# Turning the last stage's rows: through DRAM and VectorE for tiles 2 to 8, where TensorE transposed

**Profiler page.** One profiled execution on the slowest core, in us unless ns is written; L12 is line 12 of the kernel. 1 busy time (PEld: TensorE's weight loads), 2 busy tenths in 40 slices (PEclk: granted clock), 3 DMA queues, 4 the chain that ended last, 5 costly groups with the idle time before them and its releaser, 6 DMA issues.

```text
span 1247.5 us, 18050 instructions
## 1 busy us (share of the span) xinstructions
PE 1209.3 (97%) x6256; PEld 1009.3 (81%) x6256; DVE 925.0 (74%) x954; ACT 707.0 (57%) x872; POOL 407.9 (33%) x399
## 2 busy tenths in 40 slices
PE   7999898999999999899999999999999999999998
PEld 6888887788788887578888888888888888886886
DVE  4223967777783225789999999999999999987452
ACT  4321324565662113468777877787777777765221
POOL 2110017654150000234345434544454445432000
PEclk9999999999999999899999999999999999999999
DMA  6995221110262211399999999999999999985521
GB/s 245 287 271 156 64 71 35 69 55 21 95 234 102 79 59 64 124 341 397 395 374 374 380 379 363 381 375 382 386 396 386 406 400 399 377 333 203 169 98 54
DMA packets 81409, 305.01 MB, mean 244 GB/s; under 512 B 32306, under 2 KB 35074, under 8 KB 53584
## 3 DMA queue, kind: packets, MB, share of 16 engines
q1 hardware_dynamic: 71136, 286.50, 62.5%
q0 software_dynamic: 10224, 17.85, 3.8%
HBM read 281.70 MB, written 42.13 MB: 260 GB/s over the span
## 4 chain that ended last, share of the span: by engine, by line
PE 57%; DVE 1%; ACT 1%; issue 0%; DVEq 0%; ACTq 0%
PE ps L490 17%; PE ps L492 17%; PE ps L491 17%; PE ps L2028 4%; PE ps L2035 1%; PE ps L2405 1%; PE ps L2330 1%; ACT whl L1402 0%; ACT mem L1355 0%; DVE whl L458 0%; DVE mem L1973 0%; DVE mem L1972 0%; ACT mem L1357 0%; DVE ahl L455 0%; PE ps L2051 0%
## 5 line engine op out<-in xcount | busy, mean ns | idle before, releaser
L455 DVE TENSOR_TENSOR whl<-mem,whl 128x2048 fp32r<-128x2048 f32 x203 | 464.0, 2288 | 27.5 <-ACT whl L1292 20.2
L490 PE MATMUL ps<-whl,ahl 128*128 128x512 f32 x1136 | 448.1, 394 | 1.3 <-ACT mem L1151 0.8
L492 PE MATMUL ps<-whl,ahl 128*128 128x512 f32 x1136 | 436.4, 384 | 0.0
L491 PE MATMUL ps<-whl,ahl 128*128 128x512 f32 x1136 | 435.7, 384 | 0.0
L1292 ACT ACTIVATE whl<-mem 128x2048 fp32r<-128x2048 f32 x198 | 379.8, 1919 | 96.0 <-PE ps L492 94.9
L490 PEld LDWEIGHTS ps<-whl,ahl 128*128 128x128 f32 x1136 | 214.6, 189 | 43.5 <-issue 3.5
L492 PEld LDWEIGHTS ps<-whl,ahl 128*128 128x128 f32 x1136 | 213.6, 188 | 43.5
L491 PEld LDWEIGHTS ps<-whl,ahl 128*128 128x128 f32 x1136 | 214.3, 189 | 39.3
L989 POOL DMA_INDIRECT y_rows<-mem x35 | 94.6, 2703 | 289.6 <-DVE mem L1907 284.0
L1076 ACT ACTIVATE mem<-mem 128x1024 bf16<-128x1024 f32 (+1 forms) x45 | 39.7, 883 | 149.6 <-DVE mem L1812 97.4
L984 POOL DMA_INDIRECT mem<-h_rows,mem x36 | 101.1, 2809 | 43.7 <-POOL mem L1033 30.0
(11 more groups left out here) (246 smaller groups left out, 1312.8 us busy)
## 6 DMA issues: line engine op xcount, KB each, us to landing
mem<-in_w_e_gate SPq DMA_DIRECT2D x66, 1024.0 KB, 7.5
mem<-in_w_e_up SPq DMA_DIRECT2D x66, 1024.0 KB, 7.4
mem<-in_w_e_down SPq DMA_DIRECT2D x66, 1024.0 KB, 7.9
x_parts<-ahl SPq DMA_DIRECT2D x9, 1024.0 KB, 7.8
ahl<-x_parts SPq DMA_DIRECT2D x9, 1024.0 KB, 4.8
mem<-in_x_prompt SPq DMA_DIRECT2D x16, 512.0 KB, 4.0
mem<-y_rows SPq DMA_DIRECT2D x14, 512.0 KB, 5.4
mem<-in_w_in SPq DMA_DIRECT2D x4, 1024.0 KB, 10.2
```

The lines of the kernel that those rows point to most:

```text
L455: return which.tensor_tensor(out, full, hi.bitcast(F32), ALU.subtract)
L490: nc.tensor.matmul(out, act_hi, whl[:, 0, w_at], start=first, stop=False)
L491: nc.tensor.matmul(out, act_hi, whl[:, 1, w_at], start=False, stop=False)
L492: return nc.tensor.matmul(out, act_lo, whl[:, 0, w_at], start=False, stop=last)
```

**Old kernel.**

| what | us |
|---|---|
| median of 3 runs (1247.31 to 1250.53) | 1247.52 |
| the profiled execution's span | 1247.5 |
| TensorE busy | 1209.3 |
| VectorE busy | 925.0 |
| ScalarE busy | 707.0 |
| TensorE busy in each 10 us from 1140 to 1240 | 10.00 |

**Task.**

```python
    x = x + moe_ffn(h, idx, wts, lp['w_e_gate'], lp['w_e_up'], lp['w_e_down']).reshape(B, T, D)
    gate = jax.nn.sigmoid(rms_norm(x, lp['g_ple']) @ lp['w_ple_gate'])
    return x + gate * (p @ lp['w_ple_proj'])
```

**Patch.** The sum of tiles 2 to 8 is stored to a DRAM tensor `X2` and read back by four transfers, one for each quarter of the features. Each puts 32-row blocks on 32 partitions; VectorE's transpose then turns 32x32 blocks, so that features stand on partitions in the order "p k" (partition p holds features 8p to 8p+7). The gate's weights and its gains are loaded in that same order. ScalarE makes the high part from the turned tile in SBUF in one instruction, and VectorE the low part likewise. Tiles 0 and 1 are still transposed by TensorE, now with a stride of 8 features, and tile 0 only when both halves of its row are summed.

```diff
+QD = 32
+NQD = P // QD
+FQ = D // NQD
+BY_PE = 2
...
+        def x2_turns(t):
+            return NGR + t - BY_PE + 1
...
+            sp.dma_start(gains[:, KD:2 * KD], a["g_ple"][0].rearrange("(p k) -> p k", k=KD)).then_inc(s_ld, 16)
...
-            w_gate = a["w_ple_gate"][0].rearrange("(k p) n -> p k n", p=P)
+            w_gate = a["w_ple_gate"][0].rearrange("(p k) n -> p k n", k=KD)
...
+            def x2_rows_out(t):
+                sp.wait_ge(s_x2, x2_added(t))
+                sp.dma_start(X2[t], R[:, t, :]).then_inc(s_tapin, 16)
+
+            def x2_blocks_in(t):
+                sp.wait_ge(s_tapin, 16 * (1 + PH + t - BY_PE + 1))
+                if t >= BY_PE + 2:
+                    sp.wait_ge(s_wc, x2_turns(t - 2))
+                blocks = X2[t].rearrange("(s p) (q f) -> q p s f", p=QD, q=NQD)
+                for q in range(NQD):
+                    sp.dma_start(xs[t % 2][q * QD:(q + 1) * QD].rearrange("p (s f) -> p s f", f=FQ), blocks[q]).then_inc(s_xo[t % 2], 16)
...
             for t in range(NT + 3):
...
                 if Q0 + 1 <= t <= NT:
                     load_projected(t - 1)
+                if t + 2 < NT:
+                    x2_rows_out(t + 2)
                 if t >= 3:
...
+                if t + 2 < NT:
+                    x2_blocks_in(t + 2)
...
             def x2_hi(t):
+                if t >= BY_PE:
+                    act.wait_ge(s_wc, x2_turns(t))
+                    act.wait_ge(s_3g, t - 1)
+                    nc.scalar.activation(ahl[:, t % 2, 0, :], x2T[t % 2], ACT.Copy).then_inc(s_3h, 2)
+                    return
...
+            def x2_turned(t):
+                dve.wait_ge(s_xo[t % 2], 16 * (5 - t % 2) + 16 * NQD * ((t - BY_PE) // 2 + 1))
+                if t == BY_PE:
+                    dve.wait_ge(s_3p, NQ + Q0)
+                nc.vector.transpose(x2T[t % 2].rearrange("p (k s c) -> p s k c", k=KD, c=QD),
+                                    xs[t % 2].rearrange("p (s c k) -> p s k c", k=KD, c=QD)).then_inc(s_wc, 1)
+
             def x2_lo(t):
+                if t >= BY_PE:
+                    dve.wait_ge(s_3h, 2 * t + 2)
+                    lo_part(nc.vector, ahl[:, t % 2, 1, :], ahl[:, t % 2, 0, :], x2T[t % 2]).then_inc(s_3l, 2)
+                    return
...
             for t in range(NT + 1):
-                if t + 1 < NT:
+                if BY_PE <= t + 1 < NT:
+                    x2_turned(t + 1)
+                if t + 1 < BY_PE:
                     x2_lo(t + 1)
                 if t >= 1:
                     add_ple(t - 1)
+                if BY_PE <= t + 1 < NT:
+                    x2_lo(t + 1)
                 if t + 3 < NT:
                     add_experts(t + 3)
...
             def x2_transpose(t):
                 for h in range(2):
-                    pe.wait_ge(s_x2, x2_added(t) if t >= 1 else h + 1)
+                    pe.wait_ge(s_x2, x2_added(t))
                     if t >= 1:
                         pe.wait_ge(s_3l, 2 * t + h - 1)
-                    transposes(0, h, R[:, t, :], h).then_inc(s_3t, 1)
+                    strided_transposes(h, R[:, t, :], h, KD).then_inc(s_3t, 1)
...
             for t in range(NT):
-                if 1 <= t < NT - 1:
-                    x2_transpose(t + 1)
```

More of the change, by code:

```diff
@@ L159, in build_step @@
         assert top[0] <= B0 + B_SIZE, top[0] - B0
-        gain_rows = S[0:2 * KD, C + KVW:C + KVW + P]
+        gain_rows = S[0:KD, C + KVW:C + KVW + P]
         wc = [S[:, 0:TW * CG], kT_region[:, 0:TW * CG], bias_all[:, NGR * TW:NGR * TW + TW * CG],
@@ L246, in build_step @@
         q_late = [qb[0], qb[1], graw[:, D:2 * D]]
+        x2T = [raw[4][:, i * D:(i + 1) * D] for i in range(2)]
         late_banks = [(0, 1), (2, 3), (4, 7)]
@@ L253, in build_step @@
         Q = nc.dram_tensor("ple_rows", (TOKENS, D), F32).ap()
+        X2 = nc.dram_tensor("x2_rows", (NT, P, D), F32).ap()
         Y = nc.dram_tensor("y_rows", (2 * TOKENS, D), F32).ap()
@@ L265, in build_step @@
         s_ui = sem("glu_rows_by_phase_in")
-        s_xo = [sem("x_parts_out_0"), sem("x_parts_out_1")]
+        s_xo = [sem("x_parts_out_0_then_x2_blocks_in_0"), sem("x_parts_out_1_then_x2_blocks_in_1")]
         s_cv = sem("cache_v_in_then_right_half_of_first_expert_rows")
@@ L302, in build_step @@
         s_zero = sem("conv_pads_zero")
-        s_tapin = sem("taps_out_then_in_place")
+        s_tapin = sem("taps_out_then_in_place_then_x2_rows_out")
         s_ut = sem("sample_glu_then_conv_transposed")
@@ L308, in build_step @@
         s_U = sem("glu_phases_in_place")
-        s_wc = sem("conv_weights_made")
+        s_wc = sem("conv_weights_made_then_x2_turned_by_vector")
         s_cm = sem("conv_products")
@@ L560, in build_step @@
         J_PLE = job(NE, 5) + 1
-        LOADS = NH + NKV + 2 + 3 + 1 + NG + 2
+        LOADS = NH + NKV + 2 + 3 + 1 + NG + 2 + 1
         TAPS_AT = KC * HALO + NKV * P
@@ L646, in _ @@
             load_x(0)
-            for i, name in enumerate(("g_mix", "g_ple")):
-                sp.dma_start(gain_rows[i * KD:(i + 1) * KD], a[name][0].rearrange("(k p) -> k p", p=P)).then_inc(s_gn, 16)
+            sp.dma_start(gain_rows, a["g_mix"][0].rearrange("(k p) -> k p", p=P)).then_inc(s_gn, 16)
             load_chunk(0)
@@ L1094, in _ @@
             act.wait_ge(s_gt, 1)
-            nc.scalar.activation(gains, ps[:, 5, 0:2 * KD], ACT.Copy).then_inc(s_gt, 1)
+            nc.scalar.activation(gains[:, 0:KD], ps[:, 5, 0:KD], ACT.Copy).then_inc(s_gt, 1)
             act.wait_ge(s_gt, 2)
@@ L1392, in late_rows @@
                     nc.scalar.activation(q_late[t][:, h * C:(h + 1) * C], bank(b), ACT.Copy).then_inc(s_convs, 1)
+            act.wait_ge(s_ld, 16 * (LOADS + Q0))
             for c in range(4):
@@ L2053, in _ @@
             pe.wait_ge(s_id, 1)
-            pe.wait_ge(s_gn, 16 * 2)
-            nc.tensor.transpose(ps[:, 5, 0:2 * KD], gain_rows, ident[0:2 * KD, 0:2 * KD]).then_inc(s_gt, 1)
+            pe.wait_ge(s_gn, 16)
+            nc.tensor.transpose(ps[:, 5, 0:KD], gain_rows, ident[0:KD, 0:KD]).then_inc(s_gt, 1)
             for n in range(2):
```

**Predicted.** It took a loop through SyncE's load queue, 13.8 us a tile, as the bound: tile 2 summed at 1143.3, six turns to 1226, about 5 us to 1231, then 21.8 and 4.9 us give 1258 us, range 1248 to 1268.

**After the run.** Run time went up by 0.68%.

The changed kernel takes 1257.86 us (median of 4 runs, 1257.30 to 1258.71); the kernel before, timed beside it, 1249.03 us (1247.31 to 1250.93). The ratio is 1.0068, with a 95% interval of 1.0051 to 1.0085: slower by 0.7%, about 8.5 us. The profiled execution of the changed kernel took 1257.97 us, and its span is 1256.2 us against 1247.5 us before.

What follows compares the result with a forecast made beforehand.

Steps and rivals of the forecast that it cites:

- a loop through SyncE's queue: Last stage: store, wait, four block reads, next expert loads and additions take 13.8 us a tile against TensorE's 10.9.
- The gain that was lost: Last stage, TensorE: without transposes for tiles 2 to 8, 7 x 0.88 = 6.2 us less, minus about 0.7 at tile 0.
- the later start of tile 0: Start of the last stage: tile 0's transposes need both halves of the row, costing about 0.7 us.
- One turn of the loop: SyncE's queue, per tile: 3.6 + about 2.0 + 0.6 + 5.1 + 2.5 = 13.8 us.
- the store's landing: Within each turn: the 512 KB store of a tile's sum to DRAM takes 3.6 us to land.
- The issues: Within each turn: SyncE's four block-read issues at 0.4 to 0.6 us take about 2.0 us.
- the load: Within each turn: the second expert load takes 0.6 us to issue and 5.1 us to land.
- The prediction's way to the other side: Store and loads land much faster, a turn stays under 11 us, end at 1242 us; faster by over 0.3%: 0.11.
- The start of the loop: Last stage: tile 2 is summed at 1143.3 us, which is 1142.6 with the late start.
- About 5 us: After tile 8's sum at 1226: VectorE turns tile 7, adds tile 5's gated rows, takes the low part, until 1231.
- TensorE waits about 3 us a tile: Last stage: a turn of 13.8 us against 10.9 of TensorE's work leaves it waiting about 3 us a tile.

**Why the prediction was right, and where its terms were off.**

The changed kernel was predicted at 1258 us, and it takes 1257.86, 0.7% more than before. The cause was predicted as it was found: a loop through SyncE's queue that is longer than TensorE's work on a tile. But some terms of the sum were mis-sized and their errors cancelled, so that the hit to 0.2 us is luck.

- **Main cause: independent loads stand behind a wait in one in-order queue.** SyncE's program stores a tile's sum to DRAM, waits until it has landed, issues four block reads, and only then issues the next tile's expert rows. This closes a loop, as VectorE must add those rows before the next sum can be stored: store 2.6 us, four issues 1.8, load 6.1 with its issues, two additions 2.5, together 13.0 us a tile, where TensorE's products need 10.9. That this paces the stage is shown from two sides. With the expert rows issued one tile earlier and all else kept, the kernel took 1245.40 us, 0.4% less than the kernel before (1250.19 beside it), and TensorE was busy in all of 60 us where it had been busy for 51.6. With the sum stored a second time within the same wait, the kernel took 1276.79 us, 17.5 us more than the changed kernel by the ratios; an issue and a landing add 2.9 us to each of six turns, 17.4 us, though in the profiled execution the six turns grew by 20.3.
- **The gain that was lost: right.** The prediction put the transposes of seven tiles at 0.88 us each, 6.2 us, less 0.7 us for the later start of tile 0. That gain of about 5.5 us is there once the loop is gone: the kernel with the loads ahead is 5.0 us below the kernel before (3.5 to 6.6 by its interval), and the later start measures 0.8 us. With TensorE transposing all nine tiles again, and only the stride of 8 features, the new order of weights and the later start of tile 0 kept, the kernel took 1251.11 us, a ratio of 1.0012 (1.0001 to 1.0023).
- **One turn of the loop: mis-sized, 13.8 us predicted, 13.0 measured.** The step that failed is the store's landing, taken as 3.6 us from the stores of finished rows; the store of the sum lands in 2.6. In the trace of before, all but the last of those stores had loads in flight beside them (3.1 to 4.5 us); the last one, alone, also took 2.6. The issues (1.8 for 2.0) and the load (6.1 for 5.7) were near. Over six turns this is 78.0 us for 82.8. The prediction's way to the other side, a much faster landing on the emptier queue, thus came true for the store alone, and a turn stayed 2.1 us longer than TensorE's work.
- **The start of the loop: mis-sized.** The sum of tile 2 was put at 1143.3 us and came at 1144.74. The stage began 1.4 us later than in the profile of before, with no cause that shows in the change: four other kernels with the same program up to that point began it 0.3 to 3.0 us earlier than this execution.
- **"About 5 us" from the last sum to the low part of tile 7: wrong, and for an unseen reason.** It took 6.4 us. VectorE's own instructions, which the prediction counted, make 5.8 of it, as the transpose takes 2.2 us. The other 0.6 us is a wait for VectorE's output buffer: the finished rows of an earlier tile have to be stored from it first, and that store was issued behind the wait for the last sum and landed 3.6 us later. With VectorE transposing only half of each tile (1.17 us for 2.15) this time stayed at 6.45 us, because ScalarE's tanh and this store then ended the waits, and the whole kernel took 1256.29 us, not separable from the changed kernel.
- **"TensorE waits about 3 us a tile": too much.** Six turns of 13.0 us against 10.9 make 2.1 us a tile. The waits ahead of tiles 2 to 7 were 0.3 to 3.1 us and add up to 9.6, or 1.6 a tile; after the longest one, the products of that tile began at a lower clock, 12.6 us from the first start to the last end for 11.1, which took up part of the following wait.

Summed as measured: 1144.74 + 78.00 + 6.44 = 1229.18 us, two tiles of products to 1251.3, and 4.9 us after that: 1256.2 us, the span. The prediction's 1143.3 + 82.8 + 5 comes to 1231.1 and its end to 1257.8, which is 1.6 us too late. That end is a point of the profile; the device time of the changed kernel is about 1.8 us longer than its span, and the prediction left this out. The two errors cancel almost wholly.

The Trainium skill, page "DMA: Bandwidth & Descriptors", section "Rules for kernel authors", says that a DMA that reads what an earlier one wrote needs a wait on the first one's completion before it is issued. By that rule the wait itself can't be dropped; it is 2.6 us a tile in this trace, and no run here left it out. The same section of the Trainium skill advises issuing a DMA early and waiting for its semaphore late. The kernel with the earlier expert loads bears that out: by the ratios to the kernel before it is 1.0068 - 0.9960 = 0.0108 of 1250 us, 13.5 us, faster than the changed one.

**What to carry to other kernels.**

When a transfer has to wait for another one, look at what else stands behind it on the same issuing queue: here moving three lines, so that the next tile's loads go out ahead of the wait, turned a loss of 0.7% into a gain of 0.4%. To price such a change, add up the loop that it closes (landing, issues, landing, the work that feeds it), take each landing from a transfer with as much beside it as the new one will have, and compare it with the period of the engine that was the limit. Work taken off the busiest engine is worth its time only if no new loop is longer than what is left.

**What the runs showed of the hardware that was not expected.**

How long a 512 KB store from SBUF to DRAM took to land went with what else was in flight. The store of a sum took 2.6 us in the changed kernel (median of seven, at most 3.0), where SyncE waits for it before it issues loads. With the expert rows issued one tile earlier, the first of these stores, still without loads beside it, took 2.6 us as well, and the other six, with loads in flight, 3.5 to 7.3. A store of finished rows took 3.6 us in the changed kernel where it was issued 0.4 us behind a store of a sum (four of them), and the last one, alone, 2.6.

VectorE's transpose in 32x32 blocks took 2.13 to 2.19 us for 128x1024 float32 and 1.16 to 1.22 for 128x512, about 0.97 us for another 512 columns; an addition of two such tiles takes 1.22 and 0.69 us, 0.53 for another 512. The Trainium skill, page "Vector Engine (DVE) Microarchitecture Reference", section "The reshape front-end and per-opcode configuration", says that the transpose is pipelined to one element per cycle per lane. Here the transpose ran at 0.55 of the addition's rate, so if an addition does at most one element per cycle, which no run here shows, the whole instruction stays below that rate. Whether the read with a stride of 8 elements or the transpose itself costs this was not tried.

TensorE's granted clock fell to half after the longest of its waits. Its timeline in the changed kernel (product distances 0.43 us, then 0.23):

```profile
1176.95 0.47 PE L496 MATMUL ps<-whl,ahl 128*128 128x512 f32 x1 [1.69 <-DVE ahl L461]
...
1191.21 0.77 PE L496 MATMUL ps<-whl,ahl 128*128 128x512 f32 x1 [3.12 <-DVE ahl L461]
1191.77 0.63 PE L497 MATMUL ps<-whl,ahl 128*128 128x512 f32 x1
1192.20 0.63 PE L498 MATMUL ps<-whl,ahl 128*128 128x512 f32 x1
...
1204.22 0.47 PE L496 MATMUL ps<-whl,ahl 128*128 128x512 f32 x1 [0.32 <-DVE ahl L461]
```

After the wait of 3.12 us the granted clock was 0.50 from 1192 to 1194 us, the lower of its two levels (1.2 of 2.4 GHz), and it was at 1.00 again from 1195; after the wait of 1.69 us it stayed at 1.00. The tile that began at the lower clock still ended before the next one was ready (0.32 us of idle time at 1204.22), so it cost nothing here.
